# Gathering the first expert pair inside the routing stage, and issuing the router's loads from other engines

### What does this kernel compute?

```python
def second_block(x, ...):
    for i in range(DEPTH_2):                      # 2 layers
        mix = ...                                 # a mixer, ends in "@ w_out"
        x = _layer_norm(ALPHA * x + mix, ln1_g[i], ln1_b[i])
        ffn = _hier_moe(x, ...)
        x = _layer_norm(ALPHA * x + ffn, ln2_g[i], ln2_b[i])

def _hier_moe(x, w_grp, b_grp, w_exp, b_exp, w_gate, w_up, w_down):
    grp_logits = xf @ w_grp + b_grp               # 4 groups
    exp_logits = (xf @ w_exp + b_exp)             # 8 experts in each group
    ...                                           # best group, its two best experts
    hdn = jax.nn.silu(xb @ w_gate[e]) * (xb @ w_up[e])    # 1024 -> 512
    return hdn @ w_down[e]                                # 512 -> 1024
```

### Which lines change?

Four things change in the second block, in both layers.

- The first pair's one-hots are made tile by tile by VectorE inside the routing stage, each behind that tile's `place`, and TensorE gathers pair 0's rows there: tiles 0 and 1 between the last transposes and logits, where the products that nobody reads stood, tiles 2 and 3 behind the last count. ScalarE copies the result out at the routing stage's end. The token stage begins with the first gate products.
- The split of the last tile's rows moves from GpSimd to VectorE (`split_last`), behind the last one-hot.
- The router's weights are issued by ScalarE, its bias and the gain and shift columns by GpSimd; SyncE issues neither.
- VectorE takes tile 0 (in the first layer also the first half of tile 1) before it folds the router, and in the first layer `spread_router` stands later among TensorE's products; the transposes, logits and counts of that layer move by a part of a tile.

The diff, cut to what the text speaks of:

```diff
@@ -2379,7 +2378,6 @@ (token_stage, VectorE)
-                onehots(0)
                 ro.then(dve.tensor_reduce(row_or_far[:, 0:1], m.c("ge"), AX_X, ALU.add))
...
@@ -2533,10 +2531,6 @@ (token_stage, ScalarE)
-                act.wait_ge(half_gathered, 1)
-                input_half(0).then_inc(half_input, 1)
-                act.wait_ge(gathered, 1)
-                input_half(1).then_inc(input_ready, 1)
...
@@ -2671,12 +2664,13 @@ (token_stage, TensorE)
-                    if x == 0:
-                        pe.wait_ge(half_input, 1)
-                    else:
-                        pe.wait_ge(input_ready, x + 1)
+                    if x:
+                        pe.wait_ge(input_ready, x)
                     wait(pe, silu_ready, x)
                     into_hidden(x, 0)
+                    if x == 0:
+                        pe.wait_ge(one_made, 1)
+                        filled_slots().then_inc(gathered, 1)
...
@@ -2700,12 +2689,6 @@ (token_stage, TensorE)
-                m.idle_products(pe, 7, 2)
-                pe.wait_ge(onehot_ready, 1)
-                gather_half(0).then_inc(half_gathered, 1)
-                pe.wait_ge(one_made, 1)
-                filled_slots()
-                gather_half(1).then_inc(gathered, 1)
...
@@ -3182,13 +3174,6 @@ (settle_second, SyncE)
-                at = 0
-                for name, k in (("grp", GR), ("exp", E)):
-                    sp.dma_start(w[:, :, at:at + k], I[f"moe_w_{name}_2"][i].rearrange("(c p) e -> p c e", p=P)).then_inc(router_here, 16)
-                    sp.dma_start(b[:, at:at + k], I[f"moe_b_{name}_2"][i].partition_broadcast(P)).then_inc(router_here, 16)
-                    at += k
-                for j, name in enumerate(("g", "b")):
-                    sp.dma_start(ln_cols[:, j, :], columns(I[f"ln1_{name}_2"][i]), allow_slow_non_contiguous=True).then_inc(router_here, 16)
                 sp.dma_start(R.lane[:, :], small[0]).then_inc(tables_here, 16)
                 sp.dma_start(lt[:, :], small[1]).then_inc(tables_here, 16)
                 m.load_until(sp, m.moe2[i] + RING)
...
@@ -3249,31 +3234,63 @@ (settle_second, TensorE)
-                def rows_before(t):
-                    late = 5 if t in begun else 1
+                both = 1 in begun
+                turns_at = {(1, 0, 7): 0, (2, 0, 4): 1, (3, 0, 5): 2} if both else {(1, 0, 5): 0, (2, 0, 5): 1, (3, 0, 5): 2}
+                logits_at = {(2, 0, 1): 0, (2, 1, 0): 1, (3, 1, 1): 2} if both else {(1, 1, 1): 0, (2, 1, 1): 1, (3, 1, 1): 2}
+                counts_at = {(2, 1, 3): 0, (3, 0, 0): 1, (3, 1, 7): 2} if both else {(1, 1, 7): 0, (2, 1, 7): 1, (3, 1, 7): 2}
+
+                def among(t):
                     def between(a, k):
-                        if (a, k) == (0, 5):
-                            if t == 1:
-                                spread_router()
-                            turn(t - 1, 0)
-                            turn(t - 1, 1)
-                        if (a, k) == (1, late):
-                            logits(t - 1)
-                        if (t, a, k) == (NT - 1, 1, 4):
-                            turn(t, 0)
-                        if (a, k) == (1, NC - 1):
-                            count(t - 1)
+                        at = (t, a, k)
+                        if at == ((1, 1, 5) if both else (1, 0, 5)):
+                            spread_router()
+                        if at in turns_at:
+                            turn(turns_at[at], 0)
+                            turn(turns_at[at], 1)
+                        if at in logits_at:
+                            logits(logits_at[at])
+                        if at == (NT - 1, 1, 4):
+                            turn(NT - 1, 0)
+                        if at in counts_at:
+                            count(counts_at[at])
                     return between
 
                 project(0, lambda a, k: None)
                 for t in range(1, NT):
-                    project(t, rows_before(t))
-                m.idle_products(pe, 0, 1)
+                    project(t, among(t))
+                def gather(t, half, parts):
+                    for part in parts:
+                        for c in range(4 * half, 4 * half + 4):
+                            mm = pe.matmul(B[half][:, c % 4 * P:(c % 4 + 1) * P], R.parts[part][:, t, c * P:(c + 1) * P], R.oh[:, t, :, :],
+                                           start=(t == 0 and part == 0 and c % 4 == 0), stop=(t == NT - 1 and part == 2 and c % 4 == 3))
+                    return mm
+
+                pe.wait_ge(evacuated, 2 * (NT - 1))
+                pe.wait_ge(onehot_ready, 2)
+                pe.wait_ge(low, 2 * 2)
+                gather(0, 0, range(3))
                 turn(NT - 1, 1)
-                m.idle_products(pe, 0, 1)
+                gather(0, 1, range(3))
+                gather(1, 0, range(3))
                 logits(NT - 1)
-                m.idle_products(pe, 2, 3)
+                gather(1, 1, range(3))
+                pe.wait_ge(evacuated, 2 * NT)
+                m.idle_products(pe, 3, 2)
                 count(NT - 1)
+                pe.wait_ge(onehot_ready, 3)
+                pe.wait_ge(low, 2 * 3)
+                for half in range(2):
+                    gather(2, half, range(3))
+                pe.wait_ge(onehot_ready, 4)
+                for half in range(2):
+                    pe.wait_ge(high, 2 * 3 + half + 1)
+                    gather(3, half, (0,))
+                for half in range(2):
+                    pe.wait_ge(mid, 2 * 3 + half + 1)
+                    gather(3, half, (1,))
+                for half in range(2):
+                    pe.wait_ge(low, 2 * 3 + half + 1)
+                    gather(3, half, (2,)).then_inc(gathered, 1)
...
@@ -3297,6 +3314,8 @@ (settle_second, ScalarE, GpSimd)
+                for (name, k), at in zip((("grp", GR), ("exp", E)), (0, GR)):
+                    act.dma_start(w[:, :, at:at + k], I[f"moe_w_{name}_2"][i].rearrange("(c p) e -> p c e", p=P)).then_inc(router_here, 16)
...
+                for h in range(2):
+                    act.wait_ge(gathered, h + 1)
+                    act.activation(R.xe[:, 4 * h:4 * h + 4, :], B[h][:, :].rearrange("p (c s) -> p c s", c=4), ACT.Copy).then_inc(input_ready, 1)
+                act.wait_ge(input_ready, 2)
...
+                for j, name in enumerate(("g", "b")):
+                    pool.dma_start(ln_cols[:, j, :], columns(I[f"ln1_{name}_2"][i]), allow_slow_non_contiguous=True).then_inc(m.vectors_here, 16)
+                for (name, k), at in zip((("grp", GR), ("exp", E)), (0, GR)):
+                    pool.dma_start(b[:, at:at + k], I[f"moe_b_{name}_2"][i].partition_broadcast(P)).then_inc(m.vectors_here, 16)
+                for t in range(NT - 1):
...
@@ -3330,7 +3357,8 @@ (settle_second, VectorE)
-                    dve.wait_ge(router_here, 96)
+                    dve.wait_ge(router_here, 32)
+                    dve.wait_ge(m.vectors_here, 64 * (i + 1))
...
@@ -3392,26 +3420,63 @@ (settle_second, VectorE)
+                def onehot(t):
+                    if t == 0:
+                        dve.wait_ge(tables_ready, 3)
+                    dve.wait_ge(pos_ready, 2 * t + 2)
+                    dve.tensor_tensor(R.oh[:, t, :, :], lane, R.pos[:, 0:2, t:t + 1].to_broadcast([P, 2, SLOTS]), ALU.is_equal).then_inc(onehot_ready, 1)
+
+                def split_last():
+                    t = NT - 1
+                    for h in range(2):
+                        dve.wait_ge(high, 2 * t + h + 1)
+                        dve.wait_ge(low, 2 * (t - 1) + h + 1)
+                        dve.tensor_tensor(half(chunked(rest[:, :]), h), half(by_chunk(X[:, t, :]), h), half(chunked(R.parts[0][:, t, :]), h),
+                                          ALU.subtract).then_inc(less, 1)
+                    for h in range(2):
+                        dve.wait_ge(mid, 2 * t + h + 1)
+                        dve.wait_ge(less, 2 * t + h + 1)
+                        dve.tensor_tensor(R.parts[2][:, t, cut(h)], rest[:, cut(h)], R.parts[1][:, t, cut(h)], ALU.subtract).then_inc(low, 1)
+
                 dve.memset(one16[:, :], 1.0).then_inc(tables_ready, 1)
                 o.then(dve.memset(gl[:, :, :], -BIG))
-                fold_router()
...
                 take(0, 0)
                 take(0, 1)
-                centre_router()
...
+                fold_router()
+                if 1 in begun:
+                    take(1, 0)
+                    centre_router()
+                    tables()
+                    norm(0)
+                    take(1, 1)
+                    route(0)
+                    norm(1)
+                    take(2, 0)
+                    route(1)
+                    place(0)
+                    onehot(0)
+                    take(2, 1)
+                else:
+                    centre_router()
+                    tables()
+                    norm(0)
+                    take(1, 0)
+                    route(0)
```

(20 more changed lines are left out.)

39 lines of the change are left out of this document (18 added, 21 removed).

### Where does the old version spend its time?

How to read it: one execution, slowest core, us unless ns; L and a number is a source line. 1 busy time by engine, 2 the same in 40 slices (tenths; PEclk the granted TensorE clock), 3 DMA queues, 4 the chain that set the end, 5 groups by cost and what they waited for, 6 DMA issues and landing times. The chain is left out here.

```text
span 2762.4 us, 42572 instructions
## 1 busy us (share of the span) xinstructions
PE 2534.3 (92%) x17694; PEld 1282.9 (46%) x17694; DVE 916.5 (33%) x2037; ACT 644.2 (23%) x1327; POOL 258.6 (9%) x249
## 2 busy tenths in 40 slices
PE   7999898899999999999899998998998899999896
PEld 3544785443343334445444444443356544444442
DVE  2656443312211121467452201013525572210004
ACT  4423763210010011343121101112333221111101
POOL 0100463100000000000110000000004120000001
PEclk9999898899999999999999999999999999999998
DMA  9224305679999973001479999996004148999996
GB/s 323 106 80 157 103 19 196 272 328 427 428 428 429 428 313 133 24 1 62 172 295 407 428 427 427 427 419 214 6 1 190 51 177 363 427 426 427 427 427 262
DMA packets 117170, 735.83 MB, mean 266 GB/s; under 512 B 28695, under 2 KB 32051, under 8 KB 77440
## 3 DMA queue, kind: packets, MB, share of 16 engines
q1 hardware_dynamic: 108928, 703.13, 62.4%
q0 software_dynamic: 7488, 29.10, 2.6%
q10 hardware_dynamic: 576, 1.05, 0.1%
HBM read 708.31 MB, written 32.55 MB: 268 GB/s over the span
## 5 line engine op out<-in xcount | busy, mean ns | idle before, releaser
L2650 PE MATMUL bank<-ring,expert_in 128*64 128x512 f32 (+1 forms) x1840 | 429.7, 594 | 16.2 <-DMA ring<-in_moe_w_up_dram 6.1
L2668 PE MATMUL bank<-ring,hidden_T 128*64 128x512 f32 (+1 forms) x896 | 228.6, 597 | 34.9 <-ACT hidden_T L2524 29.8
L2650 PEld LDWEIGHTS bank<-ring,expert_in 128*64 128x64 f32 (+1 forms) x1840 | 136.8, 128 | 236.6 <-issue 236.4
L2379 DVE TENSOR_TENSOR hidden<-silu_gate,bank 128x512 f32<-128x512 f32 x32 | 33.7, 1055 | 577.0 <-PE bank L2650 462.7
L2620 PE MATMUL bank<-onehot,x_part 128*128 128x128 bf16 x3072 | 178.1, 220 | 0.0
L1956 PE MATMUL bank<-ring,expert_in 128*64 128x512 f32 x768 | 169.9, 598 | 4.9 <-DMA ring<-in_w_gate_dram 4.9
L2620 PEld LDWEIGHTS bank<-onehot,x_part 128*128 128x128 bf16 x3072 | 173.3, 98 | 2.4 <-issue 2.4
L2668 PEld LDWEIGHTS bank<-ring,hidden_T 128*64 128x64 f32 (+1 forms) x896 | 67.5, 129 | 138.5 <-issue 103.0
L2508 ACT ACTIVATE expert_in<-bank 128x512 f32<-128x512 f32 x64 | 34.9, 595 | 400.3 <-PE bank L2620 400.3
L2650 PE MATMUL bank<-home,expert_in 128*64 128x512 f32 (+1 forms) x320 | 112.4, 593 | 7.9 <-DMA ring<-in_moe_w_up_dram 7.9
L3592 PE MATMUL bank<-x_cols,ring 128*128 128x512 f32 x256 | 112.5, 593 | 1.3 <-PEq L220 1.3
(11 more groups left out here) (718 smaller groups left out, 3949.9 us busy)
## 6 DMA issues: line engine op xcount, KB each, us to landing
ring<-in_moe_w_gate_dram SPq DMA_DIRECT2D x48, 2048.0 KB, 22.6
ring<-in_moe_w_down_dram SPq DMA_DIRECT2D x44, 2048.0 KB, 27.3
ring<-in_moe_w_up_dram SPq DMA_DIRECT2D x42, 2048.0 KB, 24.4
ring<-in_w_gate_dram SPq DMA_DIRECT2D x24, 2048.0 KB, 22.0
ring<-in_w_up_dram SPq DMA_DIRECT2D x24, 2048.0 KB, 21.1
ring<-in_w_down_dram SPq DMA_DIRECT2D x24, 2048.0 KB, 26.7
ring<-in_w_mod_dram SPq DMA_DIRECT2D x12, 2048.0 KB, 10.1
home<-in_moe_w_gate_dram SPq DMA_DIRECT2D x8, 2048.0 KB, 17.0
```

The costliest lines, as they stand in the source:

```text
L2650: mm = pe.matmul(B[2 + 2 * part][rows, :], xe[:, c, rows], ws[e](c), start=(c == 0), stop=(c == NC - 1))
L2668: mm = pe.matmul(B[6 + b][rows, :], hT[:, c, rows], ws[e](c)[:, b * COLS:(b + 1) * COLS], start=(c == 0), stop=(c == NF - 1))
```

### What were the times without the change?

| what | value |
|---|---|
| median of 3 runs | 2758.93 us (2758.05 to 2766.9) |
| the profiled execution's own time | 2764.18 us |
| span of its trace | 2762.4 us |
| TensorE busy | 2534.3 us, 92% of the span |
| VectorE, ScalarE, GpSimd busy | 33%, 23%, 9% |
| granted TensorE clock, mean | 0.972 of full speed |
| bytes moved by DMA | 735.83 MB, mean 266 GB/s |

### What did the forecast say?

Weights set the pace in the first token stage, so routing-stage changes are handed on whole. First layer +8.5 and second -4.7 sum to +3.8 us; from the median 2758.93 that gives 2762.7, say 2763, range 2738 to 2775.

### Faster or slower?

The edit hardly moved the run time (+0.31%).

The changed kernel takes 2770.6 us (median of 7 runs, 2768.13 to 2777.97) against 2758.93 before (7 runs, 2757.46 to 2766.9). The medians lie 11.7 us apart; the ratio of the runs is 1.0031, with a 95% interval of 1.002 to 1.0042, which makes it 8.6 us slower. The interval lies above 1, so this is a small loss, just beyond the 8.3 us that the prediction took as the least that can be told from no change; the forecast was 2763 with a range of 2738 to 2775.

What follows compares the result with a forecast made beforehand.

Steps and rivals of the forecast that it cites:

- The router behind the ring loads: First routing stage: small packets wait for SyncE's large ones, so the router is complete at 1355.9 instead of 1339.13.
- Rival 1: First routing stage: small packets hardly slowed, router at about 1335; sum -26, about 2733 us; chance 0.14.
- rival 2: First routing stage: only some router-related loads slowed, router at 1345; 2752 us, or 2748 with early release; chance 0.12.
- TensorE and the end of the projection: First layer: spread 16.8 us later, 7.7 saved behind it, so the products end 9.1 us later.
- The end of the stage: Routing stage's end: one-hots, subtractions, products and copy added, some 3 us of contention back; net +2.0 (1 to 3.5).
- Rival 4: Routing stage's end adds as much as the token stage gains: +3 in each layer over the sum, 2769 us; chance 0.04.
- Pair 1's gather: Token stage: gather comes 19 us after the border, -4.1 us in the first layer and -5.4 in the second.
- The half clock behind the wait: Token stage: 0 to 3 us of half speed after the 5 us wait for pair 1's one-hots, taken as +1.5.
- GpSimd in the second layer: Second routing stage: router at 2191.5 against 2192.65, -1.2 us, depending on GpSimd's time to write descriptors.
- Rival 3: GpSimd's descriptors take 7 us per column load, making the second stage's router 2198; sum +12, 2771 us; chance 0.22.
- The sum: Both layers: +8.5 us in the first and -4.7 in the second, together +3.8 us.
- the narrower range given for the likeliest case: Whole kernel: the forecast's own range, 2754 to 2770 us; this case held chance 0.48.

Runs made afterwards that it cites:

- the dose of none, two and four ring loads: Changed kernel with none, two or all four ring loads issued before the router's weights have landed: 2753.39, 2762.76 and 2770.6 us.
- the held loads: Changed kernel with one added wait: SyncE issues the ring loads only when the router's weights have landed; 2753.39 us, ratio 0.9969.
- the run with the split on GpSimd: Changed kernel with the router's weight loads back on SyncE, and the last tile's split back on GpSimd; 2757.83 us, ratio 0.9982.
- the first try at half of the ring loads: Changed kernel meant to hold two of four ring loads; the edit took no hold, so it ran as the changed kernel; 2772.9 us, ratio 1.0048.
- the early one-hots: Changed kernel with the router's weight loads back on SyncE, and pair 1's one-hots made ahead of VectorE's table work; 2745.2 us, ratio 0.9932.
- the border filled: Kernel with router weights on SyncE and pair 1's one-hots early, plus two unread products behind the routing stage's last gather; 2738.18 us, ratio 0.991.
- The gather alone: Kernel before with only pair 0's gather in the routing stage and the split on VectorE; 2766.7 us, ratio 1.0013.

### Why was the prediction right, step by step?

**The router behind the ring loads.** Right, and it carries the loss in the first layer. The fold was put 31.6 us after the first product and came at 33.6; the dose of none, two and four ring loads shows the cause, the held loads exclude a slow ScalarE queue. The Trainium skill ("DMA: Bandwidth & Descriptors", section "Queues, rings and completion order") says that engines change between queues at packet boundaries, and the trace agrees; by its 9 to 17 descriptors to a packet the router would have come early, but here the expert router's pieces passed one to one (108 beside 119). The group router's did not (796 beside 119), which the prediction had not told apart; the fold did not wait for them. Rival 1, an early router, and rival 2, one half way, are out.

A size in that step was wrong: I gave GpSimd's queue some 150 small packets for each engine, 4,592 in all as before. It had 128 in all, and the small ones fell to 2,336. By the prediction's own price (1,490 small packets in a microsecond) that makes the router 1.5 us earlier; the large loads took longer instead, with 416 to 429 GB/s from 1344 to 1360, near the 427 that was taken, and less in the first ten microseconds (133 from 1328 to 1332).

**TensorE and the end of the projection.** Predicted 9.1 later, measured 9.8 (75.7 - 65.9). Two errors meet here: the spread came 18.7 later, not 16.8, and the products behind it saved 8.9, not 7.7.

**The end of the stage.** Predicted +2.0; measured +1.6 in the first layer (14.18 against 12.56) and +2.1 in the second. The subtractions were taken at 3.6 and took 3.56. By the prediction's terms, 3.6 spent for some 3 of contention back, moving them is a small loss; the run with the split on GpSimd shows that it was worth 4.3 us net in each stage. Rival 4, subtractions at 1.06 each and only 1.7 of contention back, is out by the same rows.

**Pair 1's gather.** Predicted 19 us behind the border; 18.96 in both layers. The half clock behind the wait: 1.5 taken, 1.6 paid in the first layer (7.15 - 5.52). In the second the clock fell at the border instead, where gate took 9.88 instead of 7.09, hidden behind VectorE's tables. Which of the two happens is a matter of the execution: the first try at half of the ring loads paid at the border in the first layer too, its gather took 5.52, and its layer was 0.5 us shorter (864.7 against 865.2).

**GpSimd in the second layer.** Rival 3 is out: a column load kept GpSimd 0.98 us, not 7. That its time, 2771, is nearly the measured 2770.6 is chance. The fold came 13.4 us in, against 13.8 predicted, and the projection ended 3.4 earlier, against 2.8.

**The sum.** First layer: 8.5 predicted, 11.7 measured. What was missing lies behind the gather of pair 1: the layer is 2.7 longer there than the sum has it. ScalarE's last gap between two pairs is 33.4 us instead of 30.1 (its rows of `silu_gate`), in the changed kernel and within 0.4 us in the seven others that have the gather but neither the early one-hots nor the filled border; with the border filled it is 30.1 again. Before, then now, with a window behind the second:

```profile
1828.12 0.61 PE L2650 MATMUL bank<-ring,expert_in 128*64 128x512 f32 x1 [1.80 <-DMA x_cols<-in_moe_w_up_dram]
1843.09 0.61 PE L2643 MATMUL bank<-ring,expert_in 128*64 128x512 f32 x1 [3.30 <-DMA x_cols<-in_moe_w_up_dram]
1845.00:1850.00 5.00, 5.00 (x22) 1.83 (x20) 0.00 (x0) 0.00 (x0) 0.00 (x0) 0.77 1.00 424
```

TensorE waits 3.30 us there for the pair's up weights instead of 1.80, and then runs in part at half clock; with the border filled the wait is 1.79. Why the weights come later after the pair's start is open. Second layer: -4.7 predicted, -7.5 measured, by the clock (1.5 that was not paid), the projection (0.6 earlier than predicted) and the stretch behind pair 1's gather (0.8 shorter). Together +4.2 against a forecast of +3.8: the closeness is luck, since the layers missed by 3.2 and 2.8 in opposite directions.

Nor is +4.2 the whole of what was measured. The other 4.4 us of the longer span lie ahead of the first routing stage, in the first block, which runs code that the change does not touch: it starts at 1324.3 before and 1328.7 after, and between 1319.5 and 1333.4 in the profiles of the experiments. Against the medians, 11.7 apart, 7.5 us lie outside the layers. Whether the changed kernels are slower there by rule or by chance no run tells; the median lies 0.6 us outside the narrower range given for the likeliest case. So the mechanism came as forecast, each layer's price within 3.2 us, and about half of the measured loss or more stays open.

**Where the expected gain of the gather went.** The gather alone moved pair 1's gather 2.5 and 3.9 us earlier, out of the 9 us by which the gates were to come earlier; the rest went mainly into the longer end of the routing stage (1.6 in the first layer) and the wait for pair 1's one-hots (4.4). The kernel with the border filled is 2738 us, 0.9% faster than before. By the layers of the profiles its 25.4 us come from the order of work (13.6), from pair 1's one-hots ahead of the tables (6.0), from GpSimd's loads (3.9), from the fill (1.6) and from the gather with the split (0.3).

### What carries over to other kernels?

Small loads that work waits for belong ahead of large ones in the same queue; a second queue does not let them overtake, it lets them alternate, for the expert router's load one small packet for one large, so that a load of many small pieces ended with the large ones. The Trainium skill ("DMA: Bandwidth & Descriptors", section "Issuing engines are not separate DMA queues") says that DMAs issued from several engines run on the same 16 DMA engines and interleave, and that this saves only the time to issue them; the trace agrees, and here the interleaving cost 20 us of the first layer. When work is moved ahead of a border, look at what stands second there: here the next pair's one-hots stood behind a table, and the gain turned into another wait until they were moved too.

### What did the runs show of the hardware?

- The same four small loads are about 2,380 packets when SyncE issues them and 128 when GpSimd does (4,592 small packets in the stage before; 2,336 after, with GpSimd's 128 among them).
- Beside SyncE's 2 MB loads a load of ScalarE's in pieces of 128 bytes passed one packet for one (108 beside 119), and landed after 33.1 us with four of them, 23.5 with two and 14.0 with none; one in pieces of 16 bytes, ahead of it, landed after 4.3 to 4.9.
- Beside subtractions on GpSimd two of VectorE's small comparisons took 2.13 us instead of 0.39, and TensorE waited 4.14 us for the count behind them instead of 0.72.
- After idle stretches of TensorE of only 0.2 to 1.7 us among short products the granted clock fell to 0.50 at the border in some executions and stayed at 1.00 in others with the same order of TensorE's work; in the one profile with two products of 0.97 us there it stayed at 1.00 in both layers.
